# Latent attention as one list of projections with pairs of heads between them

### Which function is being tuned?

```python
def shared_latent_kv(h, g_norm, w_dkv, g_kv, w_ukv, pos):
    xn = rms_norm(h, g_norm)
    ckv = xn @ w_dkv
    c_kv = rms_norm(ckv[..., :KV_LORA], g_kv)
    k_rope = rotary(ckv[..., None, KV_LORA:], pos, MLA_ROPE_THETA, MLA_ROPE)[:, :, 0]
    kv = (c_kv @ w_ukv).reshape(B, L, MLA_HEADS, MLA_NOPE + MLA_V)
    return kv[..., :MLA_NOPE], k_rope, kv[..., MLA_NOPE:]

def mla_layer(h, g_norm, w_dq, g_q, w_uq, w_o, k_nope, k_rope, v, pos, qcb, kc):
    xn = rms_norm(h, g_norm)
    c_q = rms_norm(xn @ w_dq, g_q)
    q = (c_q @ w_uq).reshape(B, L, MLA_HEADS, MLA_NOPE + MLA_ROPE)
    q_nope = q[..., :MLA_NOPE]
    q_rope = rotary(q[..., MLA_NOPE:], pos, MLA_ROPE_THETA, MLA_ROPE)
    o = mla_attention(q_nope, q_rope, k_nope, k_rope, v, qcb, kc)   # softmax(q k^T / sqrt(96), chunk-causal) v
    return h + o.reshape(B, L, MLA_HEADS * MLA_V) @ w_o
```

### What was edited?

The projections before attention become one list (`LATENT`) of 32 blocks in 8 weight slots. The gain of each latent goes into its split, and the factors of the norms are applied later: to the keys where they leave PSUM, to the values as a scale per row, to the queries in the exponential of the softmax. The rotary parts of four heads form one block and are rotated together; scores are the sum of a plain and a rotary matmul. The values are projected with tokens in the rows. Heads go in pairs, at fixed places between the blocks, and the mix has the output's features in the rows. Two queries of the meta tokens are computed apart (`meta_*`). The output projection takes the pairs' chunks as they come. GpSimd's squares, cosines and copies for this stage are gone.

```diff
--- before.py
+++ after.py
...
-    ("dq",        2, 1,  3,  8, 128,  256,    0, T,   "plain", "D"),
-    ("dkv",       1, 1,  2,  8, 128,  256,    0, T,   "plain", "D"),
-    ("dkr",       1, 1,  1,  8,  32,   32,    0, T,   "rope",  "D"),
-    ("uq",        4, 1, 16,  3,  96,  384,    0, T,   "rope",  "A"),
-    ("ukv",       2, 1, 16,  2, 128, 1024,    0, T,   "kv",    "AD"),
-    ("b_o",       4, 1,  8,  8, 128,  256,   14, T - 14, "res", "D"),
+    ("b_in",      8, 1, 32,  8, 128,  256,    0, T,   "latent", "AD"),
+    ("b_o",       4, 1,  8,  8, 128,  256,   14, T - 14, "out", "D"),
...
+LATENT = tuple([(0, "c", 0, 8, 0), (0, "c", 1, 8, 1024), (1, "c", 2, 8, 0), (1, "c", 3, 8, 1024), (2, "c", 4, 8, 0), (2, "kr", 0, 8, 1024)]
+               + [(3, "k", n, 2, 256 * n) for n in range(8)]
+               + [(4, k, m, 3, 384 * i) for i, (k, m) in enumerate((("r", 0), ("n", 0), ("n", 1), ("r", 1)))]
+               + [(5, "v", m, 2, 512 * (m % 2)) for m in range(6)]
+               + [(6, k, m, 3, 384 * i) for i, (k, m) in enumerate((("n", 2), ("n", 3), ("r", 2), ("n", 4)))]
+               + [(7, k, m, 3, 384 * i) for i, (k, m) in enumerate((("n", 5), ("r", 3), ("n", 6), ("n", 7)))])
...
+             "b_in": ((0, 1, 2, 3, 4, 5) + (0, 1, 2) * 4, (0, 1)), "b_o": ((), (0, 1, 3, 4)),
...
+SCORES_AT = {"B": (17, 19, 26, 27, 29, 31, 32, 34), "E": (5, 7, 9, 10, 12, 14, 16, 17), "O": (7, 9, 11, 13, 15, 19, 21, 23)}
...
+TURN_AT = {"B": (20, 22, 28, 29, 31, 33, 35, 36), "E": (7, 9, 11, 12, 14, 16, 18, 19), "O": (9, 11, 13, 15, 17, 21, 24, 25)}
+MIX_AT = {"B": (24, 25, 30, 31, 32, 34, 36, 37), "E": (9, 11, 13, 14, 16, 18, 19, 20), "O": (11, 13, 15, 17, 19, 23, 25, 26)}
+META_AT = (31, 32, 33, 34)
...
+            def latent_block(st, s, cs=None):
...
+                    if kind != "v":
+                        mm = passes(to, slot_at, slice(w0, w0 + width), x, c == 0, c == kcs - 1)
+                        continue
+                    if m < 4:
+                        x = [v[:, META + m // 2 * P:META + m // 2 * P + P] for v in x]
+                        rows = slice(0, P)
+                    else:
+                        x = [v[:, 0:META] for v in x]
+                        rows = slice(0, META)
+                    to = bank(bank_of(st, s), 0, 512, rows)
+                    pe.matmul(to, x[0], hi, start=c == 0, stop=False)
+                    pe.matmul(to, x[0], lo, start=False, stop=False)
+                    mm = pe.matmul(to, x[1], hi, start=False, stop=c == kcs - 1)
...
+            def latent_sum(b, blocks):
+                pe.wait_ge(sq_made, blocks[-1] + 1)
+                for m in blocks:
+                    mm = pe.matmul(bank(b, 0, T), ones[:, :], oB["sq"][:, m * T:m * T + T], start=m == blocks[0], stop=m == blocks[-1])
+                mm.then_inc(f_summed, 1)
...
+            def latent_scores(a, n):
+                pe.wait_ge(freedD, freed_d(a.st, latent("k", n)))
+                pe.wait_ge(freedA, freed_a(a.st, latent("n", n)))
+                pe.wait_ge(q_roped, 1 + n // 2 + 1)
+                if n:
+                    pe.wait_ge(maxed, a.maxed + 4 * n)
+                for t, (col, nk) in enumerate(((0, 144), (144, T))):
+                    q0 = META + t * P
+                    for e in range(2):
+                        p = slice(64 * e, 64 * e + 64)
+                        pe.matmul(bank(3 + e, col, nk), oB["qn"][p, n * T + q0:n * T + q0 + P], oB["k"][p, n * T:n * T + nk],
+                                  start=True, stop=False)
+                    for e in range(2):
+                        p, r = rope_rows_of(n, e), n // 2 * T
+                        mm = pe.matmul(bank(3 + e, col, nk), oB["qr"][p, r + q0:r + q0 + P], oB["kr"][p, 0:nk],
+                                       start=False, stop=True, tile_position=(p.start, 0))
+                mm.then_inc(scored, 1)
...
+            def latent_turn(a, n):
+                pe.wait_ge(normed, a.normed + n + 1)
+                if n:
+                    pe.wait_ge(pt_out, a.pt_out + n)
+                    pe.wait_ge(ptm2_out, n)
+                else:
+                    pe.wait_ge(freedA, freed_a(a.st, 17))
+                for e in range(2):
+                    at = (n % 2 * 2 + e) * 416
+                    for t, lo in enumerate((0, 144)):
+                        pe.transpose(bank(2, e * SEQ + t * P, P, slice(0, META)), oB["S"][:, at + lo:at + lo + META], c_("ident", 0, P))
+                    for b, lo in enumerate((16, 160, 288)):
+                        tr = pe.transpose(bank(5 + e, b * P, P), oB["S"][:, at + lo:at + lo + P], c_("ident", 0, P))
+                tr.then_inc(turned, 1)
...
+                for k, (lo, cols) in enumerate(((0, SEQ), (P, P))):
+                    for e in range(2):
+                        at = (n % 2 * 2 + e) * 384 + k * SEQ
+                        pe.matmul(bank(7, 2 + lo, cols, slice(64 * e, 64 * e + 64)), oB["V"][:, k * D + vc + 64 * e:k * D + vc + 64 * e + 64],
+                                  oB["PT"][:, at:at + cols], start=k == 0, stop=False)
+                for e in range(2):
+                    at = (n % 2 * 2 + e) * SEQ
+                    mm = pe.matmul(bank(7, 2, SEQ, slice(64 * e, 64 * e + 64)), oB["Vm"][0:META, vc + 64 * e:vc + 64 * e + 64],
+                                   oB["PTm"][0:META, at:at + SEQ], start=False, stop=True)
+                mm.then_inc(mixed, 1)
...
+            def meta_scores(a):
...
+                for n in [*range(0, PAIRS, 2), *range(1, PAIRS, 2)]:
+                    if n == 1:
+                        pe.wait_ge(meta_pe, 1)
+                    for e in range(2):
+                        p = slice(64 * e, 64 * e + 64)
+                        pe.matmul(bank(e, 2 * n, 2, slice(0, META)), oB["k"][p, n * T:n * T + META],
+                                  oB["qn"][p, n * T + q0:n * T + META], start=True, stop=False)
+                    for e in range(2):
+                        p, r = rope_rows_of(n, e), n // 2 * T
+                        mm = pe.matmul(bank(e, 2 * n, 2, slice(0, META)), oB["kr"][p, 0:META], oB["qr"][p, r + q0:r + META],
+                                       start=False, stop=True, tile_position=(p.start, 0))
+                    if n == PAIRS - 2:
+                        mm.then_inc(meta_pe, 1)
+                mm.then_inc(meta_pe, 1)
...
+            def latent_stage(st, a, out_st):
+                for c in range(KC):
+                    latent_block(st, 0, (c,))
+                    latent_block(st, 1, (c,))
+                norm_sum(N["b_attn"])
+                for s in range(2, a.last + 1):
+                    latent_block(st, s)
+                    if s == 3:
+                        latent_sum(6, (0, 1))
+                    if s == 5:
+                        latent_sum(7, (2, 3, 4))
+                    if s == 9:
+                        turn_factors()
+                    latent_steps(a, s)
+                for s in (a.last + 1, a.last + 2, a.last + 3):
+                    latent_steps(a, s)
+                out_head(out_st, a, lambda i: latent_steps(a, a.last + 4 + i))
...
-            linear(ST["dq"])
-            linear(ST["dkv"])
-            norm_sum(N["q_a"])
-            linear(ST["dkr"])
-            norm_sum(N["kv_a"])
-            linear(ST["uq"])
-            linear(ST["ukv"])
-            for e in ST["ukv"].by:
-                pe.wait_ge(freed[e], ST["ukv"].freed_end[e])
-            pe.wait_ge(roped, ST["uq"].rope + 16)
-            pe.wait_ge(k_rope, 4)
-            attend(atB, xB)
-            linear(ST["b_o"])
+            latent_stage(ST["b_in"], atB, ST["b_o"])
...
+            def latent_split(st, s):
+                act.wait_ge(done, st.turn + s + 1)
+                src_ps = bank(bank_of(st, s), 0, T)
+                act.activation(oB["sq"][:, s * T:s * T + T], src_ps, ACT.Square).then_inc(sq_made, 1)
+                act.activation(c_tile(s)[0], src_ps, ACT.Copy, scale=c_gain(s)).then_inc(latent_hi, 1)
+            def factor(q):
+                act.wait_ge(f_scaled, q + 1)
+                act.activation(ln_v[:, 0:T], xn[:, 2 * T:3 * T], ACT.Ln, scale=1.0 / (384 if q else 256), bias=eps[:, 0:1]).then_inc(f_lned, 1)
+                act.wait_ge(f_lned, q + 1)
+                to = oB["fq" if q else "fk"]
+                act.activation(to[:, :], ln_v[:, 0:T], ACT.Exp, scale=-0.5).then_inc(f_exped, 1)
+            def latent_store(st, s):
+                j, kind, m, _, _ = st.seq[s]
+                act.wait_ge(done, st.turn + s + 1)
+                b = bank_of(st, s)
+                if kind == "n":
+                    act.activation(oB["qn"][:, m * T:m * T + T], bank(b, 0, T), ACT.Copy).then_inc(freedA, 1)
+                if kind == "r":
+                    if m:
+                        act.wait_ge(q_roped, m)
+                    act.activation(oB["tmp"][:, (m + 1) % 2 * T:((m + 1) % 2 + 1) * T], bank(b, 0, T), ACT.Copy).then_inc(freedA, 1)
+                if kind == "v":
```

(192 more changed lines are left out.)

350 lines of the change are left out of this document (225 added, 125 removed).

### What does the profiler show before the change?

How to read it: one execution, slowest core, us unless ns; L and a number is a source line. 1 busy time by engine, 2 the same in 40 slices (tenths; PEclk the granted TensorE clock), 3 DMA queues, 4 the chain that set the end, 5 groups by cost and what they waited for, 6 DMA issues and landing times.

```text
span 1340.2 us, 26738 instructions
## 1 busy us (share of the span) xinstructions
PE 1280.3 (96%) x10222; PEld 1230.2 (92%) x10222; DVE 919.8 (69%) x1728; ACT 673.2 (50%) x1318; POOL 206.8 (15%) x203
## 2 busy tenths in 40 slices
PE   4998999999996799999999999999999999999999
PEld 4997799999985689999999888999999988999999
DVE  7878677776779644777767787766555676766543
ACT  4336355555443453555544675555334666555432
POOL 6200220001356001200046201100121000300000
PEclk9999799999998897999999999999999999999999
DMA  7450044434533200545446633455554333455552
GB/s 274 158 189 32 32 170 177 176 140 171 181 123 118 95 1 32 181 171 183 148 173 220 243 126 121 168 188 187 187 189 160 135 122 122 172 183 186 185 187 64
DMA packets 31713, 203.37 MB, mean 152 GB/s; under 512 B 3504, under 2 KB 4656, under 8 KB 11008
## 3 DMA queue, kind: packets, MB, share of 16 engines
q1 hardware_dynamic: 30240, 197.72, 41.3%
q0 software_dynamic: 800, 3.21, 0.6%
q10 hardware_dynamic: 576, 1.11, 0.2%
HBM read 200.98 MB, written 1.05 MB: 151 GB/s over the span
## 4 chain that ended last, share of the span: by engine, by line
PE 79%; DVE 14%; ACT 4%; issue 2%; POOL 1%; DMA 1%; SPq 0%; ACTq 0%; DVEq 0%; POOLq 0%
PE ps L761 22%; PE ps L762 22%; PE ps L763 22%; DVE w_lo L1629 6%; PE ps L1111 3%; ACT w_hi L1232 2%; PE ps L1072 2%; DVE B_q L1735 1%; DVE x_lo L1706 1%; PE ps L975 1%; PE ps L992 1%; PE ps L1007 1%; PE ps L953 1%; PE ps L855 1%; PE ps L856 1%
## 5 line engine op out<-in xcount | busy, mean ns | idle before, releaser
L1629 DVE TENSOR_TENSOR w_lo<-raw,w_hi 128x1024 fp32r<-128x1024 f32 (+2 forms) x398 | 471.2, 1220 | 123.4 <-ACT w_hi L1232 121.8
L1232 ACT ACTIVATE w_hi<-raw 128x1024 fp32r<-128x1024 f32 (+2 forms) x398 | 377.2, 993 | 223.0 <-PE ps L763 221.1
L761 PE MATMUL ps<-x_hi,w_hi 128*128 128x256 f32 (+2 forms) x1096 | 317.8, 290 | 20.3 <-DVE w_lo L1629 19.9
L762 PE MATMUL ps<-x_lo,w_hi 128*128 128x256 f32 (+2 forms) x1096 | 312.6, 285 | 0.0
L763 PE MATMUL ps<-x_hi,w_lo 128*128 128x256 f32 (+2 forms) x1096 | 311.7, 284 | 0.0
L761 PE MATMUL ps<-X_x_hi,w_hi 128*128 128x272 f32 (+2 forms) x856 | 245.0, 286 | 1.0 <-DVE h L1700 1.0
L762 PE MATMUL ps<-X_x_lo,w_hi 128*128 128x272 f32 (+2 forms) x856 | 244.2, 285 | 0.0
L763 PE MATMUL ps<-X_x_hi,w_lo 128*128 128x272 f32 (+2 forms) x856 | 243.4, 284 | 0.0
L761 PEld LDWEIGHTS ps<-x_hi,w_hi 128*128 128x128 f32 x1096 | 209.8, 191 | 24.5 <-issue 11.8
L762 PEld LDWEIGHTS ps<-x_lo,w_hi 128*128 128x128 f32 x1096 | 209.5, 191 | 0.3
L763 PEld LDWEIGHTS ps<-x_hi,w_lo 128*128 128x128 f32 x1096 | 209.6, 191 | 0.0
(11 more groups left out here) (295 smaller groups left out, 2071.8 us busy)
## 6 DMA issues: line engine op xcount, KB each, us to landing
raw<-in_weights SPq DMA_DIRECT2D x160, 1024.0 KB, 4.8
raw<-in_weights SPq DMA_DIRECT2D x32, 704.0 KB, 4.0
E_bias<-in_even_bias POOLq DMA_DIRECT2D x4, 768.0 KB, 8.0
raw<-in_weights SPq DMA_DIRECT2D x4, 576.0 KB, 3.7
raw<-in_weights SPq DMA_DIRECT2D x3, 512.0 KB, 6.9
cst<-in_consts SPq DMA_DIRECT2D x1, 1416.0 KB, 13.8
h<-in_tokens ACTq DMA_DIRECT2D x4, 272.0 KB, 8.2
out<-h SPq DMA_DIRECT2D x8, 128.0 KB, 5.0
```

The lines of the kernel that those rows point to most:

```text
L761: pe.matmul(target, hi, xs[0], start=start, stop=False)
L762: pe.matmul(target, hi, xs[1], start=False, stop=False)
L1232: act.activation(w_hi[:, to + a:to + b], raw[:, fr + a:fr + b], ACT.Copy).then_inc(hi_made, 1)
L1629: dve.tensor_tensor(w_lo[:, to + a:to + b], raw[:, fr + a:fr + b], w_hi[:, to + a:to + b].bitcast(F32), ALU.subtract).then_inc(lo_made, 1)
```

### How fast was the old version?

| what | value |
|---|---|
| time, median of 3 runs | 1341.65 us (1341.26 to 1342.32) |
| time of the profiled execution | 1342.01 us, span 1340.2 us |
| TensorE busy, matmuls | 1280.3 us (96%) |
| VectorE busy | 919.8 us (69%) |
| ScalarE busy | 673.2 us (50%) |
| GpSimd busy | 206.8 us (15%) |
| mean granted TensorE clock | 0.98 |

### What happened to the run time?

Change in run time: -2.5%.

The changed kernel takes 1307.45 us (median of 4, 1306.01 to 1312.38) against 1341.45 us: a ratio of 0.9754, 95% interval 0.9727 to 0.9781, 34 us less. The profiled execution has a span of 1306.2 us against 1340.2 us.

What follows compares the result with a forecast made beforehand. TensorE was taken to set the time nearly everywhere except the latent stage, where VectorE was full. That stage's 91 us of work plus 14 us of waits replace 144 us, 39 us less: 1303 us, between 1286 and 1320 us.

Steps and rivals of the forecast that it cites:

- a latent stage of 105 us: From first projection to start of output projection: 91 us of TensorE work plus 14 us of waits, instead of 144 us.
- A latent pair costs 1.85, 1.35 and 1.35 us: Scores, turning and mixing of one pair of heads on TensorE, scaled from the even mixer's 0.85, 0.81 and 0.80 us.
- The 300 ordinary and 36 wide matmuls of the list: Projections before attention: ordinary ones about 36.6 us at 0.122 us each, wide ones for V about 8.2 us by columns.
- The 70 us of VectorE's work beside TensorE: In the latent stage, VectorE still has some 70 us of work under TensorE's 91 us.
- the 14 us allowed for waits: TensorE's waits in the latent stage, as pairs have little to hide behind after the last projection: 14 us.
- The 9 us for sums, factors and meta queries: In the latent stage, sums, factor turns and two meta-token queries may add 9 us, an estimate.
- The output projection keeps its 192 matmuls: Output projection behind the latent stage: its count of 192 matmuls stays the same.
- The rival: Between projections, rotary-to-normalisation chains expose over 6 us per pair, 53 us or more, ending near 1346 us; slower: chance 0.03.
- 91 us of work: TensorE's work in the latent stage up to the output projection, if never starved: 91 us.
- 53 us of waits: The slower case's exposed chains over all pairs of the latent stage: 53 us or more.
- the sum itself: Latent stage: projections 36.6 and 8.2 us, pairs 37 us, extras 9 us, making 91 us, plus 14 us of waits.
- 37 us: All eight pairs' scores, turning and mixing on TensorE in the latent stage: about 37 us.

### Why was the prediction right, and which term was mis-sized?

The forecast was 1303 us, 39 us less, by a latent stage of 105 us up to the output projection, where it had been 144 us. The kernel took 1307.45 us, 34 us less, and the stage 107.6 us. Counted alike the miss was larger: the turning and mixing of the last two pairs, 5.0 us, moved behind the start of the output projection, so the 105 us answer to 112.6 us. That the total is only 4.5 us off is in part luck: some 4 us of gain outside the stage, for which the forecast had no term, made up for it.

**Main cause.** The attention's stage, output projection included, went from 168.5 to 138.8 us in the profiles, 29.7 us of the 34.0 us. Two things make up that difference, by TensorE's timeline. First, its waits fell from 23.8 to 9.1 us, 14.7 us: ahead of the attention VectorE had been full (9.3 to 9.8 us of every 10 us from 390 to 440 us) with the rotations of 16 query blocks and the key (31.1 us of those 50 us, some 8 us of it, an estimate, by sums that ran about twice as long beside GpSimd's instructions), copies of values and weight splits, and TensorE stood behind them. That VectorE's rotary work sets the pace is shown for the new order: with 12 more rotations put into VectorE's queue, 16.1 us of work, the stage grew by 15.0 to 17.6 us, 10.1 us of it TensorE's waits and the rest work at the lower clock, and the kernel took 1323.8 us; how much of that is a longer queue and how much a later rotary part was not separated. Second, TensorE's own work fell by 15 us: mixing from 27.2 to 13.2 us, as the output's features stand in the rows and 96 matmuls of 128 or 256 columns do what 160 of 64 columns did, and the turning of values and outputs, 8.9 us, is gone; the scores gave back 8.7 us, since plain and rotary parts are separate matmuls. This half is read from the two traces; no run undid it alone. The clock is no third part: it was at half for 30.7 us of the stage in both.

**What was not the cause.** Pairs between the projections look like the heart of the change, but with all pairs put behind the list the kernel took 1307.6 us and the stage 137.5 us: no loss. By the groups of the trace a pair needs 4.0 us of VectorE and 4.2 us of ScalarE against 4.8 us of TensorE, so the pairs can hide one another's chains. Taking the output projection in pieces is worth a little: with it behind all pairs the kernel took 1312.9 us, 4.0 us more than the changed kernel on the same chip, with 2.2 us more of waits and a longer stretch at half clock.

**Point by point.** "A latent pair costs 1.85, 1.35 and 1.35 us", taken by scaling from the even mixer, was near at the full clock: 2.21, 1.19 and 1.38 us, 4.8 us in all against 4.55 us. The 300 ordinary and 36 wide matmuls of the list, priced at 36.6 and 8.2 us, took 43.1 and 9.0 us. The 70 us of VectorE's work beside TensorE were 66 us (370 to 480 us), and the 14 us allowed for waits were 9.1 us. The 9 us for sums, factors and meta queries were 7.1 us. "The output projection keeps its 192 matmuls" was true, but the last two pairs' turning and mixing, 5.0 us, moved into it, and it took 31.3 us against 24.5 us. The rival, over 6 us of exposed chain per pair, did not come: TensorE waited 4.8 us for probabilities in all. (Its price was off as well: 91 us of work and 53 us of waits make the 144 us of before, and so some 1342 us, not 1346 us.)

**The step that failed** is the sum itself: it priced everything at the full clock and had no term for the granted clock, although the profile before showed a window at 0.50. In the changed kernel the clock was at half for 30.7 us of the stage, from 462 to 486 us in one piece, nearly all of it while TensorE was busy. Scores of one query tile that take 1.3 us took 2.4 us there, and the first mixing group 1.48 us in place of 0.80 us, some 1.8 times as long; by that the half clock cost about 13 us, an estimate. The pairs came to 44.7 us in place of 37 us, nearly all by the clock. The projections with the output projection came to 77.9 us in place of 69 us; some 5 us of that are clock by the same estimate. The rest is a second size that was off: nine projection matmuls between two steps of pairs took about 1.3 us at the full clock, 0.147 us each, where 48 in a row took 0.125 us each. With all pairs behind the list the projections took 72.1 us.

Without the meta queries the stage took 133.2 us, so their matmuls and the fall behind them together are worth 5.7 to 8.2 us, but 5.4 us of that are the matmuls and a wait, since the clock then fell elsewhere. Waits and sums cost 7 us less than forecast, which hid part of the miss. Of the 4 us outside the stage, 1.5 us ahead of it are spread between executions; behind it (2.9 us) two long down-projections of unchanged matmuls took 4.1 us less in all seven profiles with the change, with about 1 us lost elsewhere, and why is open.

On such falls the Trainium skill, in "TensorE: Matmul & The Clock Gate", section "HAM oscillation — how this bites in real kernels", says that waits between groups of matmuls return the engine to its half rate. The trace agrees: behind the wait for probabilities that ended at 443.7 us the window from 440 to 450 us shows a clock of 0.83. It shows a fall without any wait as well, behind 64 matmuls of two columns in 2.3 us (TensorE busy 1.93 of 2.00 us, clock 0.92, then 0.50).

That matmuls on different groups of the array's rows run at the same time is stated by the same page of the Trainium skill, "TensorE: Matmul & The Clock Gate", section "Packing small matmuls — row/col tiling". The trace agrees in part: a record of the scores took 0.20 us with one head in 128 rows (12.9 us by 64 records) and 0.14 us with two heads in different rows (2.21 us by 16 records), both at the full clock.

### What carries over to other kernels?

Charge every instruction of the bounding engine the time to the next one, and set waits apart: that ledger told which half of a large rewrite paid, where the order of the work, its most visible part, did not. Cut the queue of the helper engine that the bounding one stands behind, and choose the layout that needs no turning back. When fewer and smaller matmuls replace large ones, put a term for the granted clock into the sum, read from a stretch of the same kind.

### What did the runs show of the hardware?

The granted clock fell to half without a gap, behind a dense run of 64 matmuls of two columns, and stayed there for 24 us of nearly unbroken float32 matmuls, most of them small; yet with all pairs behind the list the clock came back to full while nothing but pairs ran, and kept it from 454 to 478 us. What decides between the two is open. Taking the cause of one fall away moved the fall to the next wait: without the meta queries the clock was at half from 472 to 485 us. Two executions of the same program differed by 2.6 us in the same stage (138.8 and 141.4 us), with 30.7 and 37.6 us of it at half clock.

Before the change, VectorE's sums of two 96x272 float32 tiles took 436 and 437 ns with GpSimd idle and 884 to 907 ns with a GpSimd instruction beside them. And 768 unchanged matmuls of a down-projection took 92.15 us in the profile of before and 90.11 us in all seven with the change or a variant of it; the cause is open.
